# mLSTM prompt denominators summed on 32 rows a head, inverted as one 128x128 tile, and spread back to 128 rows by TensorE

## What was changed

Each head's denominators are summed on 32 rows instead of 128: head h on rows 32h to 32h+31 of one 128x128 piece of PSUM. `em` is spread in the same way, into one bank by four matmuls of 32 columns, and is copied once. VectorE's |den|, maximum and reciprocal then run on one 128x128 tile. TensorE spreads a head's row of the inverse to 128 rows with a broadcast column of the identity (four matmuls of 128 columns into bank 7), ScalarE copies the bank to SBUF, and VectorE multiplies the numerators by that copy one block later: the inverse of block n-1 is spread behind the matmuls of block n, and its product is taken behind the reciprocal of block n. In a stage before this one (`SwaSample`) two semaphores that were each used once become one that counts to two; that part of the diff is left out.

```diff
...
@@ -1490,16 +1490,15 @@
         self.weights = Beside(k, 0, [([((0, SEQ), k.onehot(h, 4), k.g_a[:, 0:SEQ], 0)], mask(h)) for h in range(4)],
                               range(4, 8))
         self.scales = Beside(k, 1, [(k.pair(j, 4, (0, SEQ), k.g_cs[:, 0:SEQ]), copy(k.cs[:, j, 0:SEQ])) for j in range(2)]
-                             + [([((0, SEQ), k.onehot(h, 4), k.g_em[:, 0:SEQ], 0)], copy(k.em[:, h, 0:SEQ]))
-                                for h in range(4)], range(4, 8))
+                             + [([((0, SEQ), k.const[0:4, h:h + 1].to_broadcast([4, 32]), k.g_em[:, 0:SEQ], 32 * h)
+                                 for h in range(4)], copy(k.em[:, 0, 0:SEQ]))], range(4, 8))
 
     def pe(self, pe):
         self.columns.pe(pe)
         for i in range(4):
             self.weights.pe(pe, i)
-        for i in range(6):
-            if i < 4:
-                pe.wait_ge(self.weights.free.s, self.weights.base + i + 1)
+        for i in range(3):
+            pe.wait_ge(self.weights.free.s, self.weights.base + i + 1)
             self.scales.pe(pe, i)
 
     def dve(self, dve):
@@ -1525,9 +1524,14 @@
         k.ml_kept = k.small.at
         self.a = [k.small(f"ml_a{i}", [P, 4, P]) for i in range(2)]
         self.kw = [k.small(f"ml_kw{i}", [P, 4, 64]) for i in range(2)]
-        self.den = k.small("ml_den", [P, 4, P])
-        self.weights, self.st, self.a_ready, self.num, self.state, self.read = (
-            k.counter(f"ml_{n}") for n in ("weights", "scores", "weighted", "num", "state", "num_read"))
+        self.den = [k.small(f"ml_den{i}", [P, P]) for i in range(2)]
+        self.over = [k.small(f"ml_over{i}", [P, 4, P]) for i in range(2)]
+        self.weights, self.st, self.a_ready, self.num, self.state, self.inverse, self.read = (
+            k.counter(f"ml_{n}") for n in ("weights", "scores", "weighted", "num", "state", "inverse", "num_read"))
+        heads = lambda n: [((h * P, h * P + P), k.c("ident")[:, 32 * h:32 * h + 1].to_broadcast([P, P]), self.den[n % 2][:, :], 0)
+                           for h in range(4)]
+        copy = lambda n: lambda act, bank: act.activation(self.over[n % 2][:, :, :], blocks(bank), ACT.Copy)
+        self.inverses = Beside(k, 0, [(heads(n), copy(n)) for n in range(NBLK)], (7,))
 
     def act(self, act):
         k = self.k
@@ -1541,6 +1545,10 @@
             for h in range(4):
                 ins = act.activation(k.w_ml[:, h, c], k.w_ml[:, h, c], ACT.Exp, bias=k.c_col[:, n, h:h + 1])
             ins.then_inc(self.weights.s, 1)
+        for n in range(NBLK):
+            if n >= 2:
+                act.wait_ge(self.read.s, n - 1)
+            self.inverses.take(act, n)
         act.wait_ge(self.state.s, NBLK)
         k.store(k.O["p_C"][0, 0].rearrange("(j t) d e -> (t d) j e", t=2), k.ml_state[:, :, 0:P])
         k.store(k.O["p_n"][0, 0].rearrange("(j t) d -> (t d) j", t=2), k.ml_state[:, :, P], few=True)
@@ -1569,7 +1577,7 @@
             if n:
                 pe.wait_ge(self.state.s, n)
             else:
-                pe.wait_ge(self.spread.scales.free.s, self.spread.scales.base + 6)
+                pe.wait_ge(self.spread.scales.free.s, self.spread.scales.base + 3)
             if n >= 2:
                 pe.wait_ge(self.read.s, n - 1)
             a, kw = self.a[n % 2], self.kw[n % 2]
@@ -1580,15 +1588,22 @@
                 pe.matmul(out, k.mv_tok[:, n, h, 0:P], a[:, h, :], start=True, stop=n == 0)
                 if n:
                     pe.matmul(out, k.ml_state[rows, j, 0:P], k.qs_view[rows, j, c], start=False, stop=True)
-                out = ps[:, bank, (2 + j) * P:(3 + j) * P]
-                pe.matmul(out, k.c("ones"), a[:, h, :], start=True, stop=n == 0)
+                out = ps[32 * h:32 * h + 32, 2 + 2 * (n % 2), 2 * P:3 * P]
+                pe.matmul(out, k.c("ones")[:, 0:32], a[:, h, :], start=True, stop=n == 0)
                 if n:
-                    pe.matmul(out, k.ml_state[rows, j, P:P + 1].to_broadcast([64, P]), k.qs_view[rows, j, c],
+                    pe.matmul(out, k.ml_state[rows, j, P:P + 1].to_broadcast([64, 32]), k.qs_view[rows, j, c],
                               start=False, stop=True)
             for h in range(4):
                 last = pe.matmul(ps[64 * (h % 2):64 * (h % 2) + 64, 6, (h // 2) * (P + 1):(h // 2 + 1) * (P + 1)],
                                  kw[:, h, :], k.mv_tok[:, n, h, :], start=True, stop=True)
             last.then_inc(self.num.s, 1)
+            if n:
+                self.pe_inverse(pe, n - 1)
+        self.pe_inverse(pe, NBLK - 1)
+
+    def pe_inverse(self, pe, n):
+        pe.wait_ge(self.inverse.s, n + 1)
+        self.inverses.pe(pe, n)
 
     def dve_weigh(self, dve, n):
         k, ps, c = self.k, self.k.ps, slice(n * P, n * P + P)
@@ -1621,22 +1636,24 @@
                                                    k.cs[:, j, n * P + P - 1:n * P + P],
                                                    ps[:, 6, j * (P + 1):(j + 1) * (P + 1)], ALU.mult, ALU.add)
             ins.then_inc(self.state.s, 1)
-            num = [blocks(ps[:, 2 + 2 * (n % 2) + t, 0:2 * P]) for t in range(2)]
-            den = [blocks(ps[:, 2 + 2 * (n % 2) + t, 2 * P:4 * P]) for t in range(2)]
             if n == 0:
-                dve.wait_ge(self.spread.scales.free.s, self.spread.scales.base + 6)
-            for t in range(2):
-                ins = dve.scalar_tensor_tensor(self.den[:, t::2, :], den[t], -1.0, k.em[:, t::2, c], ALU.mult, ALU.max)
-            k.dve_link(ins)
-            for t in range(2):
-                ins = dve.tensor_tensor(self.den[:, t::2, :], self.den[:, t::2, :], den[t], ALU.max)
-            k.dve_link(ins)
-            k.dve_link(dve.reciprocal(self.den[:, :, :], self.den[:, :, :]))
-            for t in range(2):
-                ins = dve.tensor_tensor(p[:, E_MV + t:E_MV + 4:2, c], num[t], self.den[:, t::2, :], ALU.mult)
-            ins.then_inc(self.read.s, 1)
+                dve.wait_ge(self.spread.scales.free.s, self.spread.scales.base + 3)
+            den, sums = self.den[n % 2][:, :], ps[:, 2 + 2 * (n % 2), 2 * P:3 * P]
+            k.dve_link(dve.scalar_tensor_tensor(den, sums, -1.0, k.em[:, 0, c], ALU.mult, ALU.max))
+            k.dve_link(dve.tensor_tensor(den, den, sums, ALU.max))
+            dve.reciprocal(den, den).then_inc(self.inverse.s, 1)
             dve.wait_ge(self.state.s, n + 1)
-            dve.wait_ge(self.read.s, n + 1)
+            if n:
+                self.dve_divide(dve, n - 1)
+        self.dve_divide(dve, NBLK - 1)
+
+    def dve_divide(self, dve, n):
+        k, c = self.k, slice(n * P, n * P + P)
+        dve.wait_ge(self.inverses.free.s, self.inverses.base + n + 1)
+        for t in range(2):
+            num = blocks(k.ps[:, 2 + 2 * (n % 2) + t, 0:2 * P])
+            ins = dve.tensor_tensor(k.proj[:, E_MV + t:E_MV + 4:2, c], num, self.over[n % 2][:, t::2, :], ALU.mult)
+        ins.then_inc(self.read.s, 1)
 
 
 class MlstmSample(Stage):
```

More of the change, by code:

```diff
@@ L1206, in __init__ @@
             k.small(f"swas_{n}", [64, 1]) for n in ("own", "mx", "m", "nm", "d", "den", "eo", "es", "r"))
-        (self.here, self.kturn, self.kt_ready, self.scores, self.rows, self.max_ready,
+        (self.here, self.pe_turned, self.kt_ready, self.scores, self.max_ready,
          self.exps, self.probs, self.pt_ready, self.pv) = (
-            k.counter(f"swas_{n}") for n in ("here", "kturn", "kt", "scores", "rows", "max", "exps", "probs", "pt", "pv"))
+            k.counter(f"swas_{n}") for n in ("here", "turned", "kt", "scores", "max", "exps", "probs", "pt", "pv"))
         self.q_ready, self.copied, self.pturn = k.sample_signals
@@ L1260, in pe_turn_keys @@
             last = pe.transpose(ps[:, 4 + b // 4, (b % 4) * P:(b % 4) * P + P], self.kc[:, b, :], k.c("ident"))
-        last.then_inc(self.kturn.s, 1)
+        last.then_inc(self.pe_turned.s, 1)
     def act_keys(self, act):
-        act.wait_ge(self.kturn.s, 1)
+        act.wait_ge(self.pe_turned.s, 1)
         for i in range(2):
@@ L1284, in pe_rows @@
         k = self.k
-        pe.transpose(k.ps[0:64, 4, 0:P], self.st[:, :], k.c("ident")).then_inc(self.rows.s, 1)
+        pe.transpose(k.ps[0:64, 4, 0:P], self.st[:, :], k.c("ident")).then_inc(self.pe_turned.s, 1)
     def dve_max(self, dve):
         k = self.k
-        dve.wait_ge(self.rows.s, 1)
+        dve.wait_ge(self.pe_turned.s, 2)
         k.dve_link(dve.tensor_copy(self.s[:, :], k.ps[0:64, 4, 0:P]))
```

## The program it belongs to

```python
def mlstm_chunked(q, k, v, ig, fg_log, c0, n0, m0):
...
        sqk = jnp.einsum('bhtd,bhsd->bhts', qc, kc) * w
        num = carry_scale[..., None] * jnp.einsum('bhtd,bhde->bhte', qc, c) + jnp.einsum('bhts,bhse->bhte', sqk, vc)
        den = carry_scale * jnp.einsum('bhtd,bhd->bht', qc, n) + jnp.sum(sqk, axis=-1)
        h = num / jnp.maximum(jnp.abs(den), jnp.exp(-m_t))[..., None]
...
        c = decay[..., None, None] * c + jnp.einsum('bhs,bhsd,bhse->bhde', w_end, kc, vc)
        n = decay[..., None] * n + jnp.einsum('bhs,bhsd->bhd', w_end, kc)
        return (c, n, m_end), h
```

## Baseline

| what | before |
|---|---|
| median of 3 (lowest to highest) | 1882.11 us (1880.68 to 1886.02) |
| profiled execution: time, span | 1884.25 us, 1882.4 us |
| busy PE / PEld / DVE / ACT / POOL | 1723.2 / 1623.6 / 828.4 / 620.8 / 589.5 us |
| mean granted TensorE clock | 0.945 |
| granted clock, 202.7 to 217.9 and 217.9 to 225 us | 0.50, 0.50 |
| granted clock, 234.9 to 242.9 and 242.9 to 251 us | 1.00, 1.00 |
| granted clock, 251 to 259 and 259 to 271 us | 0.68, 0.50 |
| VectorE reciprocal of `ml_den`, 128x512 | 3354 ns, x4 |
| VectorE `proj<-banks,ml_den` (the product), 128x256 | 420 ns, x8 |
| ScalarE copy of a bank, 128x512 | 0.60 us |

### One profiled run, no edit

The page is one execution under the profiler, slowest core; times in us unless marked ns, Lnnn a source line. Parts: engine busy times, 40 slices in busy tenths (PEclk is TensorE's granted clock), DMA queues, the critical chain, the costliest instruction groups (busy, mean ns, idle before and its releaser), DMA issues. The chain is left out here.

```text
span 1882.4 us, 31485 instructions
## 1 busy us (share of the span) xinstructions
PE 1723.2 (92%) x13521; PEld 1623.6 (86%) x13521; DVE 828.4 (44%) x1251; ACT 620.8 (33%) x1071; POOL 589.5 (31%) x268
## 2 busy tenths in 40 slices
PE   6989888988999999999999997766998899999998
PEld 5988557986999999999998886555986899999998
DVE  4777285624521111135974443668654622121211
ACT  3343304533432222232422222245444433132312
POOL 1322102530444444443432221011531244444442
PEclk9999668998999999999999999778998999999999
DMA  4321122461433333322322111353353233333332
GB/s 119 92 80 40 40 26 68 124 202 59 127 99 91 90 91 93 97 82 80 96 72 68 45 46 38 96 157 90 102 190 123 69 90 94 95 93 90 90 91 90
DMA packets 294588, 170.64 MB, mean 91 GB/s; under 512 B 18863, under 2 KB 281183, under 8 KB 294298
## 3 DMA queue, kind: packets, MB, share of 16 engines
q1 hardware_dynamic: 253016, 123.85, 23.6%
q10 hardware_dynamic: 41434, 44.79, 7.8%
HBM read 155.91 MB, written 13.84 MB: 90 GB/s over the span
## 5 line engine op out<-in xcount | busy, mean ns | idle before, releaser
L464 POOL TENSOR_TENSOR w_lo<-w_raw,w_hi 128x1024 fp32r<-128x1024 f32 (+2 forms) x264 | 589.3, 2232 | 1275.9 <-ACT w_hi L453 1275.8
L453 ACT ACTIVATE w_hi<-w_raw 128x1024 fp32r<-128x1024 f32 (+2 forms) x264 | 254.5, 964 | 861.9 <-PE banks L392 812.9
L392 PE MATMUL banks<-xn_hi,w_hi 128*128 128x264 f32 (+2 forms) x1920 | 486.9, 291 | 2.8 <-DVE x L667 2.0
L392 PE MATMUL banks<-xn_lo,w_hi 128*128 128x264 f32 (+2 forms) x1920 | 477.2, 285 | 0.0
L392 PEld LDWEIGHTS banks<-xn_hi,w_hi 128*128 128x128 f32 (+1 forms) x1920 | 365.1, 190 | 9.4 <-issue 5.3
L392 PEld LDWEIGHTS banks<-xn_lo,w_hi 128*128 128x128 f32 (+1 forms) x1920 | 365.0, 190 | 1.4
L392 PE MATMUL banks<-xn_hi,w_lo 128*128 128x264 f32 (+2 forms) x1920 | 270.0, 285 | 1.9 <-POOL w_lo L464 1.9
L392 PE MATMUL banks<-hid_hi,w_hi 128*128 128x256 f32 (+1 forms) x1024 | 249.3, 284 | 0.0
L392 PEld LDWEIGHTS banks<-xn_hi,w_lo 128*128 128x128 f32 (+1 forms) x1920 | 242.5, 187 | 7.8 <-issue 3.8
L392 PE MATMUL banks<-hid_lo,w_hi 128*128 128x256 f32 (+1 forms) x1024 | 249.1, 283 | 0.0
L516 DVE TENSOR_TENSOR x<-banks,x 128x520 f32<-128x520 f32 x104 | 72.5, 697 | 339.3 <-PE banks L392 339.3
(11 more groups left out here) (490 smaller groups left out, 2423.9 us busy)
## 6 DMA issues: line engine op xcount, KB each, us to landing
w_raw<-in_ffn_w SPq DMA_DIRECT2D x128, 512.0 KB, 4.0
w_raw<-in_odd_w_in SPq DMA_DIRECT2D x36, 512.0 KB, 3.8
kc<-in_cache_mem_k ACTq DMA_DIRECT2D x16, 512.0 KB, 7.5
vc<-in_cache_mem_v ACTq DMA_DIRECT2D x16, 512.0 KB, 7.6
w_raw<-in_even_w_in SPq DMA_DIRECT2D x14, 512.0 KB, 3.8
w_raw<-in_odd_w_out SPq DMA_DIRECT2D x24, 256.0 KB, 2.8
w_raw<-in_mem_wk SPq DMA_DIRECT2D x8, 512.0 KB, 3.8
w_raw<-in_mem_wq SPq DMA_DIRECT2D x8, 512.0 KB, 3.9
```

Source lines behind the costliest of these rows:

```text
L392: last = pe.matmul(out, (lo if part == "lo_hi" else hi)[:, kk, 0:m], (rl if part == "hi_lo" else rh)[:, row, c0:c1], start=kk == 0 and par ...
L453: act.activation(k.w_hi[n % RING][:, 0:t["nk"], 0:t["m"]], k.w_raw[n % RING][:, 0:t["nk"], 0:t["m"]], ACT.Copy).then_inc(k.w_hi_ready.s, 1)
L464: pool.tensor_tensor(k.w_lo[n % RING][:, view[0], view[1]], k.w_raw[n % RING][:, view[0], view[1]], k.w_hi[n % RING][:, view[0], view[1]]. ...
```

## Expected

TensorE was taken to bound the stretch; -5.2 - 0.7 - 1.1 + 1.5 + 1 = -4.5 us, with 1 us taken back for a clock that rises later, gave 1878.5 us, range 1872.5 to 1887.5.

## Timing with the edit

The kernel needs nearly the same time, 0.44% more.

The changed kernel takes 1891.4 us (median of ten, 1884.12 to 1895.17) against 1883.38 us (ten, 1880.68 to 1886.02): ratio 1.0044, 95% interval [1.0034, 1.0054], about 8 us slower. The profiled execution took 1889.56 us, 5.3 us over that of the kernel before (1884.25).

The account below looks back on a forecast made before the run.

Parts of the forecast that it names:

- rival case: Blocks two to four: 32-column matmuls and new waits leave 1.2 GHz, adding some 14 us, ending at 1891 us; slower had 0.17.
- The em rows on 32 columns: Before the blocks: four groups of 32 columns run side by side, about 1.9 us for 7.19; blocks start 5.2 us earlier.
- the first weighted keys: Before the blocks: they stand 8.02 us behind the em rows, waiting for ScalarE.
- The denominator matmuls: In the blocks: 0.28 us each for 0.42, saving 1.1 us in a block of eight, about 0.7 in the first.
- a clock that rises later: Allowance in the sum: 1 us taken back from the 4.5 us saving.
- The first block: First block of the stage: narrower denominator weights save about 0.7 us.
- The third block: Third block: spread, copy and delayed product make it grow from 8.05 to about 9.5 us.
- The spread: In a block: four added spreading matmuls at 0.42 us each, 1.7 us.
- The fourth block and the end of the stage: Last block and tail: 1 us more, the short reciprocal paying for spread and copy in the tail.
- The wait: TensorE awaits the product of two blocks before: spread 1.7, copy 0.6, product 0.8, handing over 0.3 us, where 0.8 stood.

## Afterwards

### Why the prediction was wrong

The prediction forecast 1878.5 us (1872.5 to 1887.5), 3.6 us under the 1882.11 us from which it started; the kernel became about 8 us slower, ratio 1.0044 [1.0034, 1.0054]. Its rival case named 1891 us, from a clock at 1.2 GHz through blocks two to four. The time came out so, in part by luck: only the second block ran wholly at 0.50, the third at 0.84 and the fourth at 0.61, and the first lost time for a reason that neither case had.

**The main cause is TensorE's time in the four mLSTM blocks, and above all its granted clock, lost in two ways.** First, the clock does not rise under the 32-column denominator matmuls: the second block ran at 0.50 for 12.5 us, with TensorE busy all the while, where it had run at 1.00 for 7.9. With the narrow matmuls alone put into the old kernel, it took 1891.3 us, ratio 1.0043 [1.0023, 1.0063]. Second, the changed kernel makes TensorE wait for the product of two blocks before (1.8 us idle before the fourth block), and the clock falls behind that wait: the fourth block took 14.0 us. With the waits for spread and copy taken away, and every matmul and copy kept, that block took 7.5 us at full clock and the whole kernel 1878.0 us, ratio 0.9980 [0.9967, 0.9993], 12 us less than with them. With both causes taken away, the changed kernel took 1874.0 us, ratio 0.9958 [0.9943, 0.9973].

Not all of those 12 us were lost by the change. The kernel before lost its clock in the fourth block too (11.5 us at 0.65), behind 0.76 us in which TensorE stood idle; without the waits the spreading matmuls, 1.16 us, stand in that place, and the clock did not fall. Whether this filling is the reason was not tested by itself.

Point by point:

- The em rows on 32 columns, 1.9 us forecast for 7.19: 1.93 us, and the blocks began 5.2 us earlier. Alone in the old kernel this gave 1876.1 us, ratio 0.9971 [0.9957, 0.9985]. Right, and 5.2 of the 7.0 us that the forecast took off. (The forecast put the first weighted keys 8.02 us behind the em rows; that is VectorE's idle time before the keys, which come 2.9 us behind the end of the rows.) The Trainium skill, "TensorEngine Tiling (Array Packing)", Theoretical Speedup, gives up to 4x for a dimension of 32 or less; the trace agrees, 7.19 to 1.93 us is 3.7x.
- The denominator matmuls, 0.28 us estimated for 0.42 at full clock, "as any other here", which was to save 0.7 us in the first block and 1.1 in the second. This is the step that failed: the price was taken at the clock of the old trace, and of a matmul by itself. In the second block the narrow ones ran at half clock and took 0.56 us each: the block grew by 4.6 us (7.9 to 12.5), against 1 us set aside for a clock that rises later. At full clock they take 0.33 us, and a block is 0.6 us shorter for them (8.1 to 7.5, in the two kernels without the waits).
- The first block, where 0.7 us was to be saved, grew by 2.2 us instead (6.5 to 8.7), and mostly without a change of clock; the rows behind this list show how.
- The third block, from 8.05 to 9.5 us: 10.3 us, in part because the clock was still low at its start. The spread, priced at 1.7 us, took 2.08 us there at half clock, and 1.16 in the fourth block at full clock. Of the right kind, 0.8 us too small.
- The fourth block and the end of the stage, 1 us: 2.5 us (11.5 to 14.0) and 0.6 us. The wait was seen and priced at its own length; the fall of the clock behind it was not priced. This is the second step that failed. With score matmuls added in that gap, whose results nobody uses, the kernel took 1885.6 us, ratio 1.0017 [1.0004, 1.0030]: more work, less time.
- The sum in the trace: -5.2 + 2.2 + 4.6 + 2.2 + 2.5 + 0.6 = +6.9 us at the end of the stage, 10.4 over the forecast's -3.5 (-4.5 with 1 us taken back for the clock), where the rival case had 14. The two profiled executions differ by 5.3 us and the medians by 8; the rest lies outside this stretch and was not followed.
- The two causes do not add up, since either loses the clock. With the denominators alone widened again, the second block went back to 7.9 us, but TensorE then waited 1.19 us for the product, the clock fell 2.5 us later, and the last two blocks took 13.7 and 15.1 us, in an execution of 1880.84 us; the median of twelve is 1886.9 us, ratio 1.0037 [1.0021, 1.0054].

A numerator and a denominator matmul in the first block of the kernel with the denominators alone widened again, at a granted clock of 0.50:

```profile
225.30 0.63 PE L1588 MATMUL banks<-ml_a,mv_tok 128*128 128x128 f32 x2
225.73 0.64 PE L1592 MATMUL banks<-ml_a,const 128*128 128x128 f32 x2
```

The same in the changed kernel, also at 0.50:

```profile
225.03 0.79 PE L1588 MATMUL banks<-ml_a,mv_tok 128*128 128x128 f32 x2
225.76 0.64 PE L1592 MATMUL banks<-ml_a,const 128*32 128x128 f32 x2
226.32 0.80 PE L1588 MATMUL banks<-ml_a,mv_tok 128*128 128x128 f32 x2
```

The wide matmuls start every 0.43 us, as in the old kernel; where 128 and 32 columns take turns, a numerator takes 0.73 us and a denominator 0.56. The four heads took 3.7 us and 5.2 us. So about 1.5 of the 2.2 us come from the narrow matmuls at the same clock; with them alone in the old kernel the four heads took 5.2 us too.

One rival is open. In the first block the narrow matmuls also break up a run of like matmuls, and in the four traces with wide denominators the clock rose within that run or right behind it. Every run changed the width and this turn-taking together, so which of the two leaves the clock at 0.50 is not told apart.

The old trace held the warning. There, too, the clock fell in the fourth block, 2.5 us behind an idle gap; PE of the kernel before:

```profile
251.11 0.46 PE L1580 MATMUL banks<-ml_a,mv_tok 128*128 128x128 f32 x2 [0.76 <-issue]
...
253.58 0.56 PE L1584 MATMUL banks<-ml_a,const 128*128 128x128 f32 x2
254.07 0.79 PE L1586 MATMUL banks<-ml_scaled_q,ml_state 64*128 64x128 f32 x2
```

The prediction had the new wait in its sum; that such a wait can cost the clock could have been read here. That the clock would not rise under narrow matmuls could not, though the old trace did show that a busy TensorE can stay at 1.2 GHz: from 202.7 to 217.9 us it was busy 15.15 of 15.20 us at 0.50, with matmuls of four rows.

### What to carry to other kernels

Price a change in a TensorE-bound stretch at both clocks, and ask of each new wait and each narrower matmul whether the stretch keeps its clock: here 1.8 us of idle time came with 4.7 us of slower matmuls (14.0 against 7.5 us). Do not price a matmul by itself: beside wide ones, the narrow denominators cost more than the wide ones had (1.29 us for a pair in the first block, 0.86 before, at the same clock). Take the saving that stands alone (the em rows, 0.29%) apart from the rest of a change before judging the whole. A matmul made cheaper is no gain where it leaves its neighbours at half the clock.

### What the runs showed of the hardware

- Matmuls of 32 columns, alternating with those of 128, did not raise the clock: in the second block 12.5 us with TensorE busy 12.50 of them at 0.50, and three blocks in a row, 37 us, in the traced execution of the old kernel with narrow denominators. They did not lower it either: without the waits, 7.5 us of the same mixture ran at 1.00 once the 128-column spreading matmuls and scores had come between. The Trainium skill, "TensorE: Matmul & The Clock Gate", What's actually happening, has the clock set by "how busy the PE has been recently"; here the busy time of the records does not tell the stretch at 0.50 from that at 1.00.
- In the five traces where the clock fell within the blocks (before, after, em rows alone, denominators widened, gap filled), TensorE had idled for 0.68 to 1.83 us, and the first slower matmul came 0.4 to 2.5 us behind that gap. A gap of 0.48 us before the changed kernel's third block was not followed by one. In the two kernels whose last blocks had no gap and whose clock had risen, it did not fall there. Taking the wait away bears this out; the rule behind it is open.
- Matmuls of one shape followed each other faster than matmuls that take turns. With 128 rows and 128 columns throughout, they started every 0.43 us at 0.50 (first block of the old kernel) and every 0.22 us at 1.00 (first block with both causes taken away); taking turns with matmuls of 64 rows, every 0.42 us at 1.00 (second block).
'''
